# Gate rows of a mixture-of-experts stage made by three engines, copied tokens innermost, with tiles that share their first key

## The chip, the cores and the metric

The kernel runs on the 8 cores of one Trainium2 chip, each with its own program data and no exchange between cores. The metric is the time on the device, in microseconds, of the slowest core. All times are of whole executions; the profile is of one execution, and its rows are of core 7, the slowest core of that execution.

## The reference, cut to what matters

Two trunk layers (attention, retention and neighbourhood mixers), each followed by a retrieval of experts. Only the retrieval is touched:

```python
def peer(h, wq, subkeys, u_tab, v_tab):      # 8 heads, 128 keys per side, 16384 experts
    ...
        ids = jnp.take_along_axis(cidx, pos, axis=-1)   # first key * 128 + second key
        g = jax.nn.softmax(sc, axis=-1).astype(xt.dtype)
        ue = u_tab[ids]
        ve = v_tab[ids]
        a = jax.nn.gelu(jnp.einsum('thkd,td->thk', ue, xt))
        return jnp.einsum('thk,thkd->td', g * a, ve)
```

Each token picks 16 experts for each of 8 heads, so 128 slots. An expert is named by two keys from 0 to 127 and has a row of 1024 numbers in each of the tables `peer_u` and `peer_v`.

## The kernel before

In layer 0 the kernel does not gather. It computes all 16,384 experts for 256 tokens, one tile of 128 experts at a time, and multiplies each activation by a gate that is zero where a token has not picked the expert. In layer 1 each core gathers the rows of its own tokens (`gather_experts`); that part isn't touched.

**The gate-spreading stage**, `spread_gates` (L2095), turns the 128 slots of a token into a 128 by 128 table of gates. `b.slots` holds, slots on the partitions and tokens along the row, the gate (0), the first key (1), the second key (2) and the negatives of gate and first key (3, 4). For each token one matmul multiplies two tables with slots on the partitions: a row of the "first" table is the gate at the place of the slot's first key and zero elsewhere, a row of the "second" table is one at the place of the second key. Their product, 128 by 128, is the token's gates.

Tokens go in groups of four (`GROUP`), 64 groups in all (`NG`): 32 for each of the two tiles of 128 tokens. Two groups form a pair, which shares one buffer of two PSUM banks (`ps`, a ring of 4). The work of a pair:

- VectorE makes the second rows of the pair in one TENSOR_TENSOR of 128x1024 (L2205).
- The first rows of a group are four instructions of 128x128. VectorE makes them with a TENSOR_SCALAR, is_equal and then mult (L2217), or ScalarE makes them in two steps of four ACTIVATEs each (L2168: the distance to the key, L2173: Relu of gate minus gate times distance). `first_by_act` names ScalarE's groups, 5 of each 16 but for the last ones, 19 in all; VectorE has 45.
- TensorE multiplies, four matmuls for a group, in the order of the groups (L2152). It waits for the first rows from whoever makes them.
- ScalarE copies a pair from PSUM to the gate tile in SBUF (L2185), 128x1024 elements at once for the first 128 tokens, and in two parts (32 keys, 96 keys) for the second, as those go to two buffers. The gate tile is laid out [key, other key, token].

Rings hold it together: `R1` = 4 groups of VectorE's first rows, `R1A` = 2 of ScalarE's, `R2` = 4 groups of second rows. ScalarE makes the first rows of its group j+2 right after the copy of the pair with group j.

SyncE waits until 16 of the 32 pairs are copied, stores the gates of the first 128 tokens to HBM in four DMAs of 2 MB (`store_gates`, L2088), waits for all four to land (the loads go into the same SBUF), and then issues `first_loads`: for each of 5 ring places four loads of `peer_u` (L2245, 128 KB each) and one of `peer_v` (L2250, 512 KB), then 8 loads of gates (L2236). Then it waits for all 32 pairs, stores a first quarter of the second tile's gates (L2088 again), and the stage ends for all engines together (L2120 is the next stage's start on an engine).

**The expert stage**, `experts` (L2254), goes through 128 tiles e of 128 experts. VectorE turns the tile of `peer_u` in 32x32 blocks (L2350), ScalarE rounds it (L2312), VectorE forms the rest (L2355), TensorE multiplies it with the tokens (24 matmuls, `score`), ScalarE applies the Gelu (L2318), VectorE multiplies by the gates (L2365), both split the result (L2327, L2371) and the tile of `peer_v` (L2335, L2374), and TensorE adds the product to the sums (12 matmuls, `add`). L230 to L232 are the lines of the three products of a split multiplication in a helper. Before the first Gelu ScalarE waits until the first quarter of both tiles' gates lies in HBM. Tile e holds the experts whose **second** key is e: `load_u` and `load_v` read rows of 4 KB that lie 128 rows, 512 KB, apart. `load_u` brings each row in four pieces of 1 KB, so that 32x32 blocks turn it.

## Time and profile before

| | us |
|---|---|
| median of 3 runs | 2047.38 (2046.59 to 2054.67) |
| the profiled execution, its own time | 2042.59 |
| its span on the slowest core | 2040.8 |
| spans of the eight cores | 2022.5 to 2040.8 |
| gate spreading, first to last instruction of an engine (core 7) | 626.6 to 738.4 |
| expert stage of layer 0 (core 7) | 742.1 to 1479.2 |
| mean granted TensorE clock | 0.907 to 0.917 |

The span runs from the first to the last instruction of a core; the time of the same execution is 1.8 us longer. Busy shares over the whole span: TensorE's matmuls 83%, VectorE 68%, ScalarE 41%, GpSimd 14%. They average over stages of quite different kinds. The granted clock is a share of TensorE's full 2.4 GHz; 0.5 is its lower level of 1.2 GHz.

How rows of the trace are read: "L2185 ACT ACTIVATE gates_tile<-ps_gates 128x1024 f32<-128x1024 f32 x2" is the instruction of line 2185 on ScalarE (ACT), which writes gates_tile and reads ps_gates, twice in a row. PE is TensorE, PEld its loading of weights, DVE VectorE, POOL GpSimd, SPq SyncE's queue that issues DMAs. In brackets stands how long the engine had been idle before, and what ended that.

### The profile page before, as it was taken

What the parts mean: (1) busy time and instruction counts of PE and PEld (TensorE: products, weight loads), DVE (VectorE), ACT (ScalarE), POOL (GpSimd) and SP (SyncE); (2) the same over time, 40 slices, a digit from 0 to 9 for tenths busy, and PEclk for the clock granted to TensorE, in tenths of its full rate; (3) what the DMA queues carried; (4) which work ended last, traced back from release to release, by engine and by line L of the source; (5) the groups of instructions that cost most, each with busy time, mean ns of one, the idle gap of its engine ahead of it and who ended that gap; (6) DMA issues with size and microseconds to landing.
All of it is one profiled execution on the core that took longest, in us unless ns stands there. A gap on an engine that the chain in (4) does not pass through costs nothing. (4 is left out here: it accounts for less than half of the span.)

```text
span 2040.8 us, 24812 instructions; the slowest of 8 cores (2022.5 to 2040.8 us)
## 1 busy us (share of the span) xinstructions
PE 1685.1 (83%) x8860; PEld 1365.5 (67%) x8860; DVE 1380.7 (68%) x2343; ACT 837.9 (41%) x1250; POOL 283.9 (14%) x250
## 2 busy tenths in 40 slices
PE   2688877977885759999999999999989668637996
PEld 2466665766845649999999999999867556423332
DVE  5478654883898757777777777777656557594343
ACT  1222453423317964444455544455354356411000
POOL 0360020001500000000000000000023110135553
PEclk7799877997897879999999999999989969777998
DMA  9897324975620599999898888899176149407996
GB/s 260 199 290 232 92 94 136 311 254 93 148 93 1 149 203 255 248 242 242 207 211 217 210 211 210 210 211 215 54 227 206 48 155 310 167 0 223 319 338 205
DMA packets 264411, 392.74 MB, mean 192 GB/s; under 512 B 23937, under 2 KB 173729, under 8 KB 264161
## 3 DMA queue, kind: packets, MB, share of 16 engines
q1 hardware_dynamic: 215249, 319.27, 58.7%
q0 software_dynamic: 16400, 56.16, 8.7%
q10 hardware_dynamic: 32640, 15.74, 3.4%
q8 instruction: 71, 1.16, 0.3%
q14 instruction: 51, 0.42, 0.1%
HBM read 371.43 MB, written 21.71 MB: 193 GB/s over the span
## 5 line engine op out<-in xcount | busy, mean ns | idle before, releaser
L230 PE MATMUL ps_act<-h_hi,u_hi 128*128 128x256 f32 x1024 | 290.9, 284 | 18.3 <-DVE u_lo L2355 18.3
L244 ACT ACTIVATE w_high<-w_raw 128x2048 fp32r<-128x2048 f32 x93 | 177.7, 1914 | 284.6 <-PE proj_acc L232 154.8
L231 PE MATMUL ps_act<-h_lo,u_hi 128*128 128x256 f32 x1024 | 291.0, 284 | 0.0
L232 PE MATMUL ps_act<-h_hi,u_lo 128*128 128x256 f32 x1024 | 291.0, 284 | 0.0
L254 DVE TENSOR_TENSOR w_low<-w_raw,w_high 128x2048 fp32r<-128x2048 f32 x86 | 203.9, 2377 | 69.0 <-PE proj_acc L232 34.6
L230 PEld LDWEIGHTS ps_act<-h_hi,u_hi 128*128 128x128 f32 x1024 | 197.5, 193 | 23.6 <-DVE u_lo L2355 18.7
L2374 DVE TENSOR_TENSOR v_lo<-gates_tile,v_hi 128x1024 fp32r<-128x1024 f32 x128 | 156.9, 1225 | 80.6 <-ACT v_hi L2335 80.5
L254 POOL TENSOR_TENSOR w_low<-w_raw,w_high 128x2048 fp32r<-128x2048 f32 x7 | 33.7, 4815 | 1261.8 <-ACT w_high L244 1261.8
L230 PE MATMUL expert_acc<-v_hi,w_hi 128*128 128x512 f32 x512 | 200.9, 392 | 0.2 <-DVE v_lo L2374 0.2
L231 PEld LDWEIGHTS ps_act<-h_lo,u_hi 128*128 128x128 f32 x1024 | 197.6, 193 | 4.9
L231 PE MATMUL expert_acc<-v_lo,w_hi 128*128 128x512 f32 x512 | 200.7, 392 | 0.0
L232 PE MATMUL expert_acc<-v_hi,w_lo 128*128 128x512 f32 x512 | 199.2, 389 | 0.0
L232 PEld LDWEIGHTS ps_act<-h_hi,u_lo 128*128 128x128 f32 x1024 | 197.4, 193 | 0.0
L2350 DVE STREAM_TRANSPOSE gates_tile<-gates_tile 128x1024 f32<-128x1024 f32 x128 | 158.4, 1239 | 11.9 <-PEq L2120 9.1
L230 PE MATMUL proj_acc<-w_high,h_hi 128*128 128x512 f32 x296 | 123.5, 417 | 52.0 <-DVE w_low L254 35.0
L2355 DVE TENSOR_TENSOR u_lo<-gates_tile,u_hi 128x1024 fp32r<-128x1024 f32 x128 | 156.7, 1225 | 1.3 <-ACT u_hi L2312 1.0
L2312 ACT ACTIVATE u_hi<-gates_tile 128x1024 fp32r<-128x1024 f32 x128 | 134.8, 1053 | 5.1 <-DVE gates_tile L2350 5.0
L2335 ACT ACTIVATE v_hi<-gates_tile 128x1024 fp32r<-128x1024 f32 x128 | 135.4, 1058 | 2.5 <-issue 0.6
L2505 DVE CUSTOM_DVE_ANT_0 products<-u_rows,ps_token 128x1024 f32<-128x1024 f32 x52 | 63.5, 1222 | 107.5 <-DMA u_rows<-peer_u_in,expert_ids 104.7
L2327 ACT ACTIVATE w_hi<-gates_tile 128x256 fp32r<-128x256 f32 x128 | 53.4, 417 | 189.8 <-PE expert_acc L232 186.3
L232 PE MATMUL proj_acc<-w_high,h_lo 128*128 128x512 f32 x296 | 120.7, 408 | 0.0
L231 PE MATMUL proj_acc<-w_low,h_hi 128*128 128x512 f32 x296 | 120.4, 407 | 0.0
(367 smaller groups left out, 3396.2 us busy)
## 6 DMA issues: line engine op xcount, KB each, us to landing
w_raw<-w_in_in SPq DMA_DIRECT2D x64, 1024.0 KB, 9.3
gates_tile<-peer_u_in SPq DMA_DIRECT2D x512, 128.0 KB, 6.2
gates_tile<-peer_v_in SPq DMA_DIRECT2D x128, 512.0 KB, 6.9
late_rows<-w_mod_in SPq DMA_DIRECT2D x32, 512.0 KB
next_rows<-w_mod_in SPq DMA_DIRECT2D x32, 512.0 KB
gates_tile<-gate_scratch ACTq DMA_DIRECT2D x120, 128.0 KB, 6.7
w_raw<-w_branch_in SPq DMA_DIRECT2D x12, 1024.0 KB, 7.9
proj<-w_mod_in SPq DMA_DIRECT2D x16, 512.0 KB, 7.8
```

The lines of the kernel that those rows point to most:

```text
L230: pe.matmul(out, ah, bh, start=first, stop=False, skip_group_check=True)
L231: pe.matmul(out, ah, bl, start=False, stop=False, skip_group_check=True)
L232: return pe.matmul(out, al, bh, start=False, stop=last, skip_group_check=True)
L244: act.activation(b.whi[:, n % b.spl, :], b.wraw[:, raw, :], ACT.Copy).then_inc(high, 1)
L254: dve.tensor_tensor(b.wlo[:, n % b.low_spl, :], b.wraw[:, (n + first) % RAW, :], b.whi[:, n % b.spl, :].bitcast(F32), ALU.subtract).then_i ...
L2312: act.activation(uhi[:, e % 2, :], u_t[:, e % 2, :], ACT.Copy).then_inc(u_high, 1)
L2327: act.activation(whi[:, e % 2, :], wt[:, e % 2, :], ACT.Copy).then_inc(w_high, 1)
L2335: act.activation(vhi[:, e % 2, :], v[:, e % ROW_RING, :], ACT.Copy).then_inc(v_high, 1)
L2350: dve.transpose(u_t[:, e % 2, :].rearrange("p (k m c) -> p m k c", m=4, c=32), u[:, e % ROW_RING, :].rearrange("p (m k c) -> p m k c", m=4 ...
L2355: dve.tensor_tensor(ulo[:, e % 2, :], u_t[:, e % 2, :], uhi[:, e % 2, :].bitcast(F32), ALU.subtract)\
L2374: dve.tensor_tensor(vlo[:, e % 2, :], v[:, e % ROW_RING, :], vhi[:, e % 2, :].bitcast(F32), ALU.subtract).then_inc(v_low, 1)
L2505: dve.tensor_tensor_reduce(prod[:, :], u[:, t % RING, :], xb[:, t % 2].rearrange("p c n -> p (c n)"), 1.0, 0.0, ALU.mult, ALU.add, accum_o ...
```

## The change

First rows are now made by three engines. Of each 16 groups ScalarE makes 3 (g mod 16 in 3, 8, 13), GpSimd 3 (1, 5, 9) and VectorE 10; over the 64 groups that is 12, 12 and 40. GpSimd runs the same four TENSOR_SCALARs as VectorE, with a ring of 2 and a semaphore of its own. VectorE's ring shrinks from 4 to 3.

The matmul's two operands change places, so that the second key comes out on the partitions and the first key along the row. The copy out of PSUM walks the 8 tokens of the pair innermost: it reads PSUM at a step of 512 bytes and writes runs of 8 neighbouring words, where before it read PSUM in order and wrote at a step of 512 bytes. It moves as many elements in as many instructions.

A tile of experts is now the 128 experts with **first** key e. Its rows are neighbours in HBM: 512 KB in one piece. The DMAs have the same number, the same sizes of piece and the same places in SBUF.

```diff
--- before.py
+++ after.py
@@ -2102,22 +2102,42 @@
     PAIRS = NG // 2
     PS = 4
     QK = NK // 4
-    first_by_act = [g for g in range(NG) if g % 16 in (2, 5, 8, 11, 14) and g < NG - 2]
-    first_by_dve = [g for g in range(NG) if g not in first_by_act]
-
-    R1, R1A, R2 = 4, 2, 4
+    first_by_act = [g for g in range(NG) if g % 16 in (3, 8, 13) and g < NG - 2]
+    first_by_pool = [g for g in range(NG) if g % 16 in (1, 5, 9)]
+    first_by_dve = [g for g in range(NG) if g not in first_by_act and g not in first_by_pool]
+
+    R1, R1A, R1P, R2 = 3, 2, 2, 4
     with ExitStack() as ctx:
         hots = lambda name, n: ctx.enter_context(sbuf(nc, name, [P, n, GROUP, NK], F32))
         gm1_first = ctx.enter_context(sbuf(nc, "gates_tile_1_first", [P, QK, P], F32))
 
         kept_in = (((b.gm0, 0, NK),), ((gm1_first, 0, QK), (b.gm1, QK, NK)))
         away = ctx.enter_context(sbuf(nc, "distance", [P, GROUP, NK], F32))
-        first, first_act = hots("first_key", R1), hots("first_key_act", R1A)
+        first, first_act, first_pool = hots("first_key", R1), hots("first_key_act", R1A), hots("first_key_pool", R1P)
         second = hots("second_key", R2)
         ps = ctx.enter_context(psum(nc, "ps_gates", [P, PS, 2, 512], F32))
         iota = b.cst[:, C_IO:C_IO + NK]
-        with stage(nc, "first_made", "first_made_act", "second_made", "measured", "summed", "stored", "kept") as (
-                first_made, first_made_act, second_made, measured, summed, stored, kept), nc.Block() as block:
+        with stage(nc, "first_made", "first_made_act", "first_made_pool", "second_made", "measured", "summed", "stored",
+                   "kept") as (
+                first_made, first_made_act, first_made_pool, second_made, measured, summed, stored,
+                kept), nc.Block() as block:
+            def plain_first_rows(eng, rows, made, mine, ring, j):
+
+                g = mine[j]
+                if j >= ring:
+
+                    eng.wait_ge(summed, mine[j - ring] + 1)
+                for i in range(GROUP):
+                    n = g * GROUP + i
+                    last = eng.tensor_scalar(rows[:, j % ring, i, :], iota, b.slots[:, 1, n:n + 1],
+                                             b.slots[:, 0, n:n + 1], ALU.is_equal, ALU.mult)
+                last.then_inc(made, 1)
+
+            @block.gpsimd
+            def _(pool):
+                for j in range(len(first_by_pool)):
+                    plain_first_rows(pool, first_pool, first_made_pool, first_by_pool, R1P, j)
+
             @block.sync
             def _(sp):
                 sp.wait_ge(stored, PAIRS // 2)
@@ -2138,6 +2158,10 @@
                         j = first_by_act.index(g)
                         pe.wait_ge(first_made_act, j + 1)
                         one = first_act[:, j % R1A]
+                    elif g in first_by_pool:
+                        j = first_by_pool.index(g)
+                        pe.wait_ge(first_made_pool, j + 1)
+                        one = first_pool[:, j % R1P]
                     else:
                         j = first_by_dve.index(g)
                         pe.wait_ge(first_made, j + 1)
@@ -2149,7 +2173,7 @@
 
                         pe.wait_ge(stored, pair - PS + 1)
                     for i in range(GROUP):
-                        last = pe.matmul(ps[:, pair % PS, g % 2, i * NK:i * NK + NK], one[:, i, :], two[:, i, :],
+                        last = pe.matmul(ps[:, pair % PS, g % 2, i * NK:i * NK + NK], two[:, i, :], one[:, i, :],
                                          start=True, stop=True, skip_group_check=True)
                     last.then_inc(summed, 1)
 
@@ -2182,8 +2206,7 @@
                     act.wait_ge(summed, 2 * pair + 2)
                     src = ps[:, pair % PS].rearrange("p g (n i) -> p i (g n)", n=GROUP)
                     for gm, first_key, end in kept_in[t]:
-                        last = act.activation(gm[:, :, n:n + 2 * GROUP].rearrange("p i n -> p n i"),
-                                              src[:, first_key:end, :].rearrange("p i n -> p n i"), ACT.Copy)
+                        last = act.activation(gm[:, :, n:n + 2 * GROUP], src[:, first_key:end, :], ACT.Copy)
                     last.then_inc(stored, 1)
 
                     for j, before in enumerate(first_by_act[:-R1A]):
@@ -2207,22 +2230,11 @@
                                       b.slots[:, 2, start:start + 2 * GROUP].unsqueeze(2)
                                       .to_broadcast([P, 2 * GROUP, NK]), ALU.is_equal).then_inc(second_made, 1)
 
-                def first_rows(j):
-                    g = first_by_dve[j]
-                    if j >= R1:
-
-                        dve.wait_ge(summed, first_by_dve[j - R1] + 1)
-                    for i in range(GROUP):
-                        n = g * GROUP + i
-                        last = dve.tensor_scalar(first[:, j % R1, i, :], iota, b.slots[:, 1, n:n + 1],
-                                                 b.slots[:, 0, n:n + 1], ALU.is_equal, ALU.mult)
-                    last.then_inc(first_made, 1)
-
                 for g in range(NG):
                     if g % 2 == 0:
                         second_rows(g // 2)
                     if g in first_by_dve:
-                        first_rows(first_by_dve.index(g))
+                        plain_first_rows(dve, first, first_made, first_by_dve, R1, first_by_dve.index(g))
 
 
 def expert_rows(b):
@@ -2239,7 +2251,7 @@
 
 def load_u(b, a, l, eng, e, u_in):
 
-    src = a["peer_u"][l].rearrange("(m c e) (i n) -> e i c m n", e=NK, i=4, m=4)[e]
+    src = a["peer_u"][l].rearrange("(e m c) (i n) -> e i c m n", e=NK, i=4, m=4)[e]
     u = expert_rows(b)[0]
     for i in range(4):
         eng.dma_start(u[32 * i:32 * i + 32, e % ROW_RING, :].rearrange("p (m n) -> p m n", m=4), src[i])\
@@ -2247,7 +2259,7 @@
 
 
 def load_v(b, a, l, eng, e, v_in):
-    eng.dma_start(expert_rows(b)[1][:, e % ROW_RING, :], a["peer_v"][l].rearrange("(p i) d -> i p d", i=NK)[e])\
+    eng.dma_start(expert_rows(b)[1][:, e % ROW_RING, :], a["peer_v"][l].rearrange("(i p) d -> i p d", i=NK)[e])\
         .then_inc(v_in[e % ROW_RING], 16)
```

On ScalarE, at the start of the stage, before (distance and first_key_act are the two steps of first rows, gates_tile the copy of a pair):

```order
L2168 ACTIVATE distance<-cst,slots_t 128x128 x4
L2173 ACTIVATE first_key_act<-distance,slots_t 128x128 x4
L2168 ACTIVATE distance<-cst,slots_t 128x128 x4
L2173 ACTIVATE first_key_act<-distance,slots_t 128x128 x4
L2185 ACTIVATE gates_tile_5132<-ps_gates 128x8x128 x2
L2168 ACTIVATE distance<-cst,slots_t 128x128 x4
L2173 ACTIVATE first_key_act<-distance,slots_t 128x128 x4
L2185 ACTIVATE gates_tile_5132<-ps_gates 128x8x128
L2168 ACTIVATE distance<-cst,slots_t 128x128 x4
L2173 ACTIVATE first_key_act<-distance,slots_t 128x128 x4
L2185 ACTIVATE gates_tile_5132<-ps_gates 128x8x128 x2
L2168 ACTIVATE distance<-cst,slots_t 128x128 x4
```

And now:

```order
L2192 ACTIVATE distance<-cst,slots_t 128x128 x4
L2197 ACTIVATE first_key_act<-distance,slots_t 128x128 x4
L2192 ACTIVATE distance<-cst,slots_t 128x128 x4
L2197 ACTIVATE first_key_act<-distance,slots_t 128x128 x4
L2209 ACTIVATE gates_tile_5132<-ps_gates 128x128x8 x2
L2192 ACTIVATE distance<-cst,slots_t 128x128 x4
L2197 ACTIVATE first_key_act<-distance,slots_t 128x128 x4
L2209 ACTIVATE gates_tile_5132<-ps_gates 128x128x8 x3
L2192 ACTIVATE distance<-cst,slots_t 128x128 x4
L2197 ACTIVATE first_key_act<-distance,slots_t 128x128 x4
L2209 ACTIVATE gates_tile_5132<-ps_gates 128x128x8 x2
```

Over the 16 pairs of the first 128 tokens 11 sets of first rows stood ahead of the last copy, and now 8 do; the copies are as many and their shape is turned from 128x8x128 to 128x128x8.

On GpSimd, which had nothing between the end of the scores' stage (L1670, L1761) and layer 1 (L436), with the difference marked:

```order
 L1670 TENSOR_TENSOR column_equal<-column_equal,key_index_f 128x2048 x2
 L1761 UNCONDITIONAL_BRANCH
+L2136 UNCONDITIONAL_BRANCH
+L2132 TENSOR_SCALAR first_key_pool<-cst,slots_t 128x128 x48
+L2123 UNCONDITIONAL_BRANCH
 L436 UNCONDITIONAL_BRANCH
 L254 TENSOR_TENSOR w_low<-w_raw,w_high 128x2048
```

All 48 TENSOR_SCALARs stand in a block of their own, and no other work of GpSimd has moved.

## Rows read from the trace of the kernel before

**Rows 1.** The cores of the profiled execution: span, mean granted TensorE clock.

```profile
core 7: 2040.8 us, clock 0.907
```

**Rows 2.** Busy time by stretch, core 7; after the length PE, PEld, DVE, ACT, POOL; clock, DMA share, GB/s.

```profile
626.00:686.00 60.00, 43.45 (x280) 41.19 (x281) 47.48 (x119) 58.91 (x106) 0.00 (x0) 0.80 0.00 1
```

**Rows 3.** Groups by line, 620 to 780 us: busy us, mean ns | idle before, releaser.

```profile
L2152 PE MATMUL ps_gates<-second_key,first_key_act 128*128 128x128 f32 x152 | 25.9, 323 | 25.5 <-ACT first_key_act L2173 25.5
```

**Rows 4.** Order of time, 622 to 645 us: where the stage begins.

```profile
626.62 1.22 DVE L2205 TENSOR_TENSOR second_key<-cst,slots_t 128x1024 f32<-128x1024 f32 x1 [2.06 <-PEq L1761]
```

**Rows 5.** Order of time, SyncE's DMA queue, 680 to 800 us: start, length, what.

```profile
686.76 20.61 SPq L2088 DMA_DIRECT2D gate_scratch<-gates_tile  x4
718.60 3.08 SPq L2245 DMA_DIRECT2D gates_tile<-peer_u_in  x4
...
722.19 1.85 SPq L2245 DMA_DIRECT2D gates_tile<-peer_u_in  x4
...
734.08 6.43 SPq L2236 DMA_DIRECT2D gates_tile<-gate_scratch  x8
740.55 1.18 SPq L2088 DMA_DIRECT2D gate_scratch<-gates_tile_first  x1
```

**Rows 6.** Order of time, 740 to 761 us, where the expert stage begins.

```profile
745.79 0.58 PE L230 MATMUL ps_act<-h_hi,u_hi 128*128 128x256 f32 x1 [11.58 <-DVE u_lo L2355]
...
757.48 0.38 ACT L2318 ACTIVATE gates_tile<-ps_act 128x256 f32<-128x256 f32 x1 [5.57 <-DMA gate_scratch<-gates_tile_first]
...
760.12 0.58 PE L230 MATMUL ps_act<-h_hi,u_hi 128*128 128x256 f32 x1 [6.70 <-DVE u_lo L2355]
```

**Rows 7.** Order of time, TensorE, 1000 to 1012 us: two add(e) begin here.

```profile
1006.06 0.40 PE L230 MATMUL expert_acc<-v_hi,w_hi 128*128 128x512 f32 x1
...
1011.68 0.40 PE L230 MATMUL expert_acc<-v_hi,w_hi 128*128 128x512 f32 x1
```

**Rows 8.** Order of time, 645 to 660 us: the gate-spreading stage.

```profile
644.10 3.71 ACT L2185 ACTIVATE gates_tile<-ps_gates 128x1024 f32<-128x1024 f32 x2
...
645.64 1.22 DVE L2205 TENSOR_TENSOR second_key<-cst,slots_t 128x1024 f32<-128x1024 f32 x1
646.77 1.11 DVE L2217 TENSOR_SCALAR first_key<-cst,slots_t 128x128 f32<-128x128 f32 x4
647.61 1.23 ACT L2168 ACTIVATE distance<-cst,slots_t 128x128 f32<-128x128 f32 x4
647.80 1.23 DVE L2205 TENSOR_TENSOR second_key<-cst,slots_t 128x1024 f32<-128x1024 f32 x1
...
650.43 1.87 ACT L2185 ACTIVATE gates_tile<-ps_gates 128x1024 f32<-128x1024 f32 x1
...
650.58 2.08 PE L2152 MATMUL ps_gates<-second_key,first_key_act 128*128 128x128 f32 x8 [3.39 <-ACT first_key_act L2173]
```

**Rows 9.** ScalarE's groups by line and shape, whole span.

```profile
L1813 ACT ACTIVATE gates<-ps_slots 128x1024 f32<-128x1024 f32 x1 | 1.0, 1023 | 4.7 <-PE ps_slots L1889 4.7
```

**Rows 10.** GpSimd's groups by line and shape, whole span.

```profile
L1157 POOL TENSOR_TENSOR proj<-proj,ret_gain 128x128 f32<-128x128 f32 x8 | 3.8, 510 | 3.5 <-ACT proj L1126 3.5
L790 POOL TENSOR_SCALAR log_work<-log_work 128x8 f32<-128x8 f32 x14 | 3.7, 265 | 1.2
```

**Rows 11.** Order of time, 585 to 622 us: VectorE beside GpSimd.

```profile
586.32 0.29 DVE L1697 TENSOR_TENSOR exps<-best_sums 128x128 f32<-128x128 f32 x1
...
598.24 4.51 POOL L1670 TENSOR_TENSOR column_equal<-column_equal,key_index_f 128x2048 f32<-128x2048 f32 x1 [42.51 <-DVE column_equal L1719]
...
598.33 4.56 DVE L1697 TENSOR_TENSOR exps<-best_sums 128x128 f32<-128x128 f32 x1
```

**Rows 12.** Busy time by stretch, core 7, columns as in rows 2.

```profile
420.00:440.00 20.00, 17.67 (x77) 13.93 (x76) 16.37 (x12) 6.66 (x4) 0.00 (x0) 1.00 0.92 308
686.00:718.00 32.00, 20.94 (x149) 19.67 (x149) 25.44 (x66) 31.80 (x67) 0.00 (x0) 0.89 0.90 263
...
1000.00:1400.00 400.00, 400.00 (x2565) 365.05 (x2564) 306.63 (x357) 199.90 (x286) 0.00 (x0) 1.00 0.90 211
```

## Prediction

> **What bounds the kernel now.** I read the cores first. No core waits for another, and core 7 ends last [rows 1], so its times decide. The change touches two stages of it, the spreading of gates and the start of the expert stage, and the order of the rows that the whole expert stage loads.
>
> Then the busy time by stretch. From 626 to 686 us ScalarE is busy for 58.91 of 60 us, VectorE for 47.48, TensorE for 43.45 at a mean granted clock of 0.80 [rows 2]. So ScalarE sets the pace of the first 128 tokens. The groups by line agree: TensorE idles for 25.5 us until ScalarE's first rows are there [rows 3].
>
> Third, SyncE's queue, as it says what the stage's length is worth. The stage begins at 626.6 [rows 4]. SyncE's stores start at 686.76, when 16 pairs are copied; its loads start at 718.60, when the stores have landed, and its last store is issued at 740.55 [rows 5]. The end of the stage hangs on this chain: 60.2 us for the first half, 31.8 us for the stores, 22.0 us to issue 33 loads. The second half of the spreading lies beside it.
>
> Fourth, the begin of the expert stage. TensorE starts at 745.79. Then ScalarE's first Gelu waits until 757.48 for the quarter stored at 740.55, and TensorE goes on at 760.12 after 6.7 us of idleness [rows 6]. From there it doesn't pause: one expert tile takes 5.62 us (1006.06 to 1011.68) [rows 7]. All that comes later is moved as a block. The gain is thus what moves the restart at 760.12 forward.
>
> **The change part by part.** First the ledgers of the first half, engine by engine.
>
> *ScalarE.* A set of first rows takes from 647.61 to 650.43, 2.82 us, and two copies take from 644.10 to 647.61, 1.76 us each [rows 8]. Before there are 11 sets and 16 copies: 31.0 + 28.2 = 59.2 us, against 60.2 measured. Now there are 8 sets, 22.6 us. The price of the turned copy isn't in the trace. From below, a copy of 1024 elements that is in order on both sides takes 1.02 us [rows 9]; from above it takes 1.76 as now. Worse than now can't be excluded, since no row reads PSUM at a step. I take 1.3, nearer the ordered copy, as runs of 8 words replace the step of 512 bytes on the SBUF side. ScalarE then needs 22.6 + 16 x 1.3 = 43.4 us (38.9 to 50.8).
>
> *VectorE with GpSimd.* VectorE's second rows take 1.13 us (645.64 to 646.77), its four first rows 1.03 us (646.77 to 647.80) [rows 8]. For 16 pairs and 20 groups (22 before) that is 18.1 + 20.6 = 38.7 us. GpSimd makes 6 groups, 24 TENSOR_SCALARs of 128x128. Bounds for one are 0.27 us, the mean for 8 elements, and 0.51 us for a TENSOR_TENSOR of 128x128, which reads two inputs [rows 10]. I take 0.36, as it has one input and the full length: 8.6 us (6.5 to 12.2).
>
> That work is not free beside VectorE. At 598.33 VectorE started a TENSOR_TENSOR of 128x128. It takes 0.29 us alone (586.32), and here it took 4.56 us and ended only with GpSimd's instruction of 4.51 us [rows 11]. The two engines exclude each other there. So I add the ledgers instead of taking the longer one: 38.7 + 8.6 = 47.3 us, plus 2.5 us for the last group's matmuls and the last copy, 49.8 us (47.7 to 53.4).
>
> The Trainium skill (SBUF — State Buffer, Who interferes with whom) states that VectorE's TENSOR_TENSOR with two SBUF inputs excludes a GpSimd instruction that reads SBUF, and that a TENSOR_SCALAR in a two-port mode excludes any. By it both of VectorE's forms here exclude GpSimd's, which speaks against this change. The row of 4.56 us agrees for the first form, and no row read here shows the second.
>
> *TensorE.* Its 43.45 us of work in the first 60 us were 280 records at 8 for a group [rows 2]; 32 groups are then 39.7 us at a clock of 0.80, below the others. Four matmuls take 2.08 us in a stretch at the lower clock [rows 8], so 32 groups are 67 us if it stays there throughout: that is the engine which is late next. The exchange of its operands changes no shape and costs nothing. VectorE's ring of 3 costs nothing while VectorE is the slow one. GpSimd's new waits hold up nobody but TensorE, since its queue has nothing behind them in this stage.
>
> The first half thus falls from 60.2 to 49.8 us: **-10.4 us** (-6.8 to -12.5; with the copy at 1.76, ScalarE's 50.8 and its tail give -7.6).
>
> *The second half* has the same 47.3 us of VectorE and GpSimd. It ends near 626.6 + 2 x 47.3 + 4 = 725 us. SyncE's chain comes to 626.6 + 49.8 + 31.8 + 20 = 728. The cover is thus 3 us only: if the loads get faster than I think, the spreading itself is what is late next.
>
> *The loads.* The stores are untouched, 31.8 us stay. For the loads' rate rows give: in the expert stage 211 GB/s at a DMA share of 0.90, so 234 GB/s when full; stores of gates 263 at 0.90, so 292; loads of w_in 308 at 0.92, so 335 [rows 12]. Between 234 (no change) and 335 for the new order I take 260, nearer the same pieces of 1 KB and 4 KB. Issuing then takes 20 us instead of 22. Its floor is some 16 us: five times four loads in 1.85 us, as the fastest, where late ones take 3.08, and the gates' 8 loads in about 6 [rows 5]. So **-2 us** (0 to -6). The quarter lands 16.9 us after its issue (740.55 to 757.48), mostly behind the queue of loads ahead of it; a tenth faster makes **-1.8 us** (0 to -5). TensorE's first scores, done 6.7 us before 760.12, move with the stage's end and stay ahead of the quarter.
>
> In the steady stage a faster load is worth nothing: TensorE is busy for 400 of 400 us [rows 12].
>
> **Sum.** -10.4 - 2 - 1.8 = -14.2 us. Against the profiled execution's own time of 2042.6 that is 2028.4. The median of the runs is 4.8 us higher, and the comparison is made with medians, so I forecast 2047.4 - 14.2 = **2033 us**.
>
> **The rivals.**
>
> *More than that.* GpSimd fits into VectorE's gaps, the copy takes about 1 us, and the loads come at 290 or more. The first half is then 38.9 + 3 = 42 us, so -18, and the loads give -5: 2024. For it speaks that only one form of VectorE is shown to be excluded; against it that VectorE has few gaps where it sets the pace.
>
> *Much the same.* The exchange between two engines in short turns costs more than the sum, or the copy gains nothing, and the loads stay at 234. The first half then gives -3 to -7 and nothing follows: 2040 to 2044. Against it: ScalarE's three sets less are certain.
>
> The Trainium skill (DMA: Bandwidth & Descriptors, Latency and other measured facts) gives 207 GB/s for rows 512 KiB apart against 214 for a full rate, in copies of another kind. By it the loads would gain 3%, the two terms of the loads would be about 1 us together, and the sum 2036.
>
> *Slower.* With a tile in 512 KB of neighbouring rows, a core's 16 DMA engines read one narrow piece of HBM at once. One tile needs 1.18 MB in 5.62 us, 210 GB/s, and the full rate is 234 [rows 7, 12]. A fall of more than 10% makes the loads the bound for all 128 tiles: at 200 GB/s a tile takes 5.9 us, 128 x 0.28 = +36 us, less 10 gained: 2073. Nothing in the trace shows such a fall, but the margin is thin.
>
> *Not what it says.* GpSimd may lag so that TensorE waits for it. If each of its four instructions waits for one of VectorE's 1.13 us, a group takes 4 x (1.13 + 0.36) = 6 us, and six groups 36 us. That is below 47, so it hides.
>
> **How the numbers follow.** A measurement of this kernel can tell about 0.5%, 10 us, from no change; "faster" is below 2037.1. The forecast with its bounds (2028 to 2037) has 0.48, "more" (2020 to 2028) 0.18, "much the same" (2035 to 2047) 0.26, of which 0.04 lies below the bound, "slower" 0.08. So faster 0.70, same 0.22, slower 0.08. The range of 2020 to 2045 leaves out the slower case and the rims of the others.
>
> **What would show it.** SyncE's stores start near 676 instead of 687, its last store near 728, TensorE's restart near 746. ScalarE is no longer busy throughout the first half, VectorE is, with TENSOR_TENSORs well over 1.22 us where GpSimd runs. GpSimd's rows read 0.3 to 0.6 us, the copy's 1.0 to 1.5 us instead of 1.95. Loads run above 234 GB/s at a full share. I am wrong if VectorE's rows keep their lengths, if the copies are as long as before, if the stores start after 682, or if TensorE idles inside the expert stage after its restart.

## The result, and the profile after

The median of 15 runs is 2038.52 us for the change and 2054.67 for the kernel before in the same session; some runs of either fall into a slower state, and without those the medians are 2036.12 (13 runs) and 2049.14 (10 runs), and all ratios below are of such runs. The ratio is **0.9931 [0.9911, 0.995]**, about -14 us where -14.2 was forecast. A second session gave 0.9957 [0.9919, 0.9995], about -9. The profiled execution took 2027.23 us, with core 4 the last to end at 2025.7.

Busy time by stretch, core 4 of the change. After the length stand PE, PEld, DVE, ACT, POOL, the granted clock, DMA share and GB/s.

```profile
626.00:674.00 48.00, 38.45 (x272) 34.39 (x272) 43.96 (x106) 38.24 (x80) 39.52 (x32) 0.91 0.00 1
674.00:706.00 32.00, 27.84 (x210) 24.59 (x209) 31.58 (x77) 24.88 (x60) 21.19 (x16) 1.00 0.89 266
1000.00:1400.00 400.00, 400.00 (x2564) 365.07 (x2564) 306.63 (x357) 199.87 (x285) 0.00 (x0) 1.00 0.85 211
```

ScalarE was busy for 58.91 of 60 us [rows 2] and now is for 38.24 of 48. VectorE is the busiest, and in the second half it has hardly a gap (31.58 of 32). TensorE in the steady stage is as before [rows 12].

The groups by line, 620 to 780 us of the change:

```profile
L2132 POOL TENSOR_SCALAR first_key_pool<-cst,slots_t 128x128 f32<-128x128 f32 x48 | 60.7, 1278 | 20.7 <-PE ps_gates L2176 13.1 <-POOLq L1761 7.6
L2176 PE MATMUL ps_gates<-first_key,second_key 128*128 128x128 f32 x320 | 47.4, 294 | 14.1 <-DVE first_key L2132 13.5
L2228 DVE TENSOR_TENSOR second_key<-cst,slots_t 128x1024 f32<-128x1024 f32 x32 | 39.0, 1219 | 6.5 <-PE ps_gates L2176 4.2 <-PEq L1761 2.1
L2209 ACT ACTIVATE gates_tile<-ps_gates 128x1024 f32<-128x1024 f32 x16 | 16.1, 1015 | 9.0 <-PE ps_gates L2176 9.0
L2176 PE MATMUL ps_gates<-first_key_pool,second_key 128*128 128x128 f32 x96 | 13.7, 289 | 1.4 <-POOL first_key_pool L2132 1.4
```

Two rows of the same view of the kernel before:

```profile
L2152 PE MATMUL ps_gates<-second_key,first_key 128*128 128x128 f32 x360 | 54.7, 314 | 6.6 <-DVE first_key L2217 6.5
L2185 ACT ACTIVATE gates_tile<-ps_gates 128x1024 f32<-128x1024 f32 x16 | 30.1, 1947 | 0.4 <-PE ps_gates L2152 0.4
```

Three readings. The copy takes 1.015 us; before it was 1.947. TensorE waited 25.5 us for ScalarE [rows 3] and 6.5 for VectorE; now it waits 13.5 us for VectorE, 1.4 for GpSimd and not at all for ScalarE. And the row that the forecast's rule of exclusion rests on is unchanged: VectorE's second rows take 1.219 us (1.22 in rows 8), while GpSimd's instruction takes 1.278 us instead of the 0.36 that I took.

The instructions of GpSimd's tile in the change, with their durations as ns, minimum/median/maximum:

```profile
L2132 POOL TENSOR_SCALAR first_key_pool<-cst,slots_t x48: 790/867/2115, 626.1 to 699.0; 128x128 f32<-128x128 f32 x48
```

VectorE's first rows read 331/340/431 in the same view, its second rows 1209/1215/1276: in the whole stage none of the 32 was held up for an instruction of GpSimd. The order of time shows one of GpSimd's long ones at once, where the stage begins:

```profile
626.04 1.28 ACT L2192 ACTIVATE distance<-cst,slots_t 128x128 f32<-128x128 f32 x4 [0.28 <-PEq L1761]
626.06 1.23 DVE L2228 TENSOR_TENSOR second_key<-cst,slots_t 128x1024 f32<-128x1024 f32 x1 [2.07 <-PEq L1761]
626.08 2.12 POOL L2132 TENSOR_SCALAR first_key_pool<-cst,slots_t 128x128 f32<-128x128 f32 x1 [7.63 <-POOLq L1761]
...
631.88 2.08 PE L2176 MATMUL ps_gates<-first_key_pool,second_key 128*128 128x128 f32 x8 [1.44 <-POOL first_key_pool L2132]
...
634.00 1.23 DVE L2228 TENSOR_TENSOR second_key<-cst,slots_t 128x1024 f32<-128x1024 f32 x1 [3.52 <-PE ps_gates L2176]
```

VectorE's second rows and GpSimd's first row begin 0.02 us apart. VectorE's take 1.23 us as always, GpSimd's ends at 628.20, 0.91 us after VectorE's. So GpSimd waited. Its first group is the stage's second, and TensorE is ready before it: at 631.88 TensorE has waited 1.44 us, its matmuls of that group take another 2.08, and VectorE waits 3.52 us for them at 634.00, as they free its ring.

SyncE's queue of the change, which carried the argument of rows 5:

```profile
673.59 20.77 SPq L2088 DMA_DIRECT2D gate_scratch<-gates_tile  x4
704.48 2.36 SPq L2257 DMA_DIRECT2D gates_tile<-peer_u_in  x4
...
716.93 4.33 SPq L2248 DMA_DIRECT2D gates_tile<-gate_scratch  x8
721.30 0.70 SPq L2088 DMA_DIRECT2D gate_scratch<-gates_tile_first  x1
```

And the begin of the expert stage, as in rows 6:

```profile
726.10 0.58 PE L230 MATMUL ps_act<-h_hi,u_hi 128*128 128x256 f32 x1 [15.07 <-DVE u_lo L2367]
...
734.97 0.39 ACT L2330 ACTIVATE gates_tile<-ps_act 128x256 f32<-128x256 f32 x1 [2.38 <-DMA gate_scratch<-gates_tile_first]
...
737.61 0.58 PE L230 MATMUL ps_act<-h_hi,u_hi 128*128 128x256 f32 x1 [3.51 <-DVE u_lo L2367]
```

The chain is the same one, shorter in three of its four links: half 47.5 us (60.2), stores to first load 30.9 (31.8), loads to the quarter's store 16.8 (22.0), from there to the restart 16.3 (19.6).

One execution's slowest core isn't always the same, so for all kernels below I read these four stretches on each of the eight cores and took the median (us). "All" is from the begin of the spreading to TensorE's restart, "experts" from there to the end of the expert stage, "span" the median of the cores' spans.

```
kernel                  half  stores  loads  to restart   all   experts   span
before                  60.1   31.4   21.4      18.2     131.4   717.1   2033.2
change                  47.8   31.2   17.1      16.7     112.8   717.4   2019.7
change again (e9)       48.2   31.2   19.4      16.7     115.2   716.9   2016.7
e1 split only           54.5   32.0   20.4      18.3     125.0   717.2   2022.9
e2 copy only            47.7   31.4   21.1      18.7     119.2   717.1   2024.0
e3 tiles' rows only     60.3   30.9   19.8      15.8     126.9   716.9   2023.5
e8 all but the split    47.7   31.0   19.7      17.3     115.2   716.9   2014.0
e4 no GpSimd            49.5   31.0   19.9      16.4     116.8   716.9   2016.6
e5 GpSimd beside        50.3   31.0   18.9      16.0     116.0   716.9   2016.5
e7 nine for VectorE     42.4   31.9   17.5      17.0     108.8   717.2   2018.7
e12 the same again      42.6   32.1   18.2      16.5     109.2   717.2   2012.3
e11 level, no GpSimd    47.3   30.9   18.3      16.2     113.4   716.9   2014.5
```

The half repeats within 0.4 us between two runs of one kernel, the loads within 2.3. The span carries more than these stretches: the spreading begins anywhere from 617.9 to 628.1 us.

### The profile page after: what moved, and what is told of

Read it like the earlier page. It is cut to its first block and busy times, and to the rows that moved or that the text cites. A ratio compares the mean times of both kernels' runs of the same rounds, so it can differ in the third digit from the quotient of the medians.

```text
span 2025.7 us, 24778 instructions; the slowest of 8 cores (2005.6 to 2025.7 us)
## 1 busy us (share of the span) xinstructions
PE 1685.7 (83%) x8860; PEld 1366.1 (67%) x8860; DVE 1376.7 (68%) x2323; ACT 793.8 (39%) x1194; POOL 339.8 (17%) x298
## 5 line engine op out<-in xcount | busy, mean ns | idle before, releaser
L230 PE MATMUL ps_act<-h_hi,u_hi 128*128 128x256 f32 x1024 | 291.0, 284 | 18.6 <-DVE u_lo L2367 18.6
```

Source lines behind the costliest of these rows:

```text
L230: pe.matmul(out, ah, bh, start=first, stop=False, skip_group_check=True)
```

## The experiments

Where a diff below is shown, its minus side is the change (e1, e4, e5, e7, e11) or the kernel before (e2, e3), and its plus side the run; `...` marks what is left out.

**e1, the new division alone.** The copy, the operands' order and the tiles' rows are as before; GpSimd makes 3 groups of 16, ScalarE 3, VectorE 10.

```diff
-                        pe.matmul(..., two[:, i, :], one[:, i, :], ...)
+                        pe.matmul(..., one[:, i, :], two[:, i, :], ...)
-                        act.activation(gm[:, :, n:n + 2 * GROUP], src[:, first_key:end, :], ACT.Copy)
+                        act.activation(gm[...].rearrange("p i n -> p n i"), src[...].rearrange("p i n -> p n i"), ACT.Copy)
```

> Only the division of the first rows over three engines, with the old walk of the copy and the old tiles. Theory A (the prediction's: GpSimd's time adds to VectorE's ledger): VectorE and GpSimd 47.3 us, ScalarE 22.6 + 16 x 1.76 = 50.8 us plus a tail of 1.8, so the first half falls from 60.1 to about 52.6 us, and with it the total by some 7.5 us (ratio 0.9963). Theory B (GpSimd gives way to VectorE, and VectorE hardly pays): the same number for the half, since ScalarE's slow copies bound it either way, but VectorE's TENSOR_TENSORs keep their 1.22 us and GpSimd's TENSOR_SCALARs take 0.8 us and more. Both: the loads stay as before, 22 us from the first load to the quarter's store.

Measured: ratio 0.9991 [0.9966, 1.0017], half 54.5 us. The groups by line of e1:

```profile
L2132 POOL TENSOR_SCALAR first_key_pool<-cst,slots_t 128x128 f32<-128x128 f32 x48 | 61.0, 1282 | 21.5 <-PE ps_gates L2176 13.8 <-POOLq L1761 7.6
L2176 PE MATMUL ps_gates<-second_key,first_key 128*128 128x128 f32 x320 | 47.0, 295 | 19.0 <-DVE first_key L2132 12.1 <-ACT gates_tile_later L2209 5.1 <-ACT gates_tile L2209 1.4
L2209 ACT ACTIVATE gates_tile<-ps_gates 128x1024 f32<-128x1024 f32 x16 | 29.8, 1964 | 2.9 <-PE ps_gates L2176 2.9
```

While the copy is long, taking 3 sets from ScalarE gives 5.6 us of the half, and ScalarE is still the slow one: 8 sets and 16 copies of 1.76 us [rows 8] are 50.8 us, and it waited 2.9 us for TensorE. TensorE waited 6.5 us for a free PSUM buffer, 5.1 of them in the second half (gates_tile_later). GpSimd's rows are as long as in the change.

**e2, the copy's walk alone.**

```diff
-                        act.activation(gm[...].rearrange("p i n -> p n i"), src[...].rearrange("p i n -> p n i"), ACT.Copy)
+                        act.activation(gm[:, :, n:n + 2 * GROUP], src[:, first_key:end, :], ACT.Copy)
```

> Only the walk of the copy, tokens innermost. Both theories: the copy falls from 1.95 to 1.02 us as a row. ScalarE's ledger is 11 sets x 2.82 + 16 x 1.02 = 47.3 us, VectorE's 22 groups x 1.03 + 16 x 1.13 = 40.8 us. If the half is paced by ScalarE, it takes 48 to 49 us, which is all that the whole change reached (47.9 us): total -11 to -12 us (ratio 0.994). The rival (the copy matters only together with the division): the half stays above 52 us.

Measured: ratio 0.9956 [0.9924, 0.9988], half 47.7 us. In the groups by line of e2 the copy reads

```profile
L2185 ACT ACTIVATE gates_tile<-ps_gates 128x1024 f32<-128x1024 f32 x16 | 15.6, 1006 | 1.5 <-PE ps_gates L2152 1.5
```

So the walk alone gives the whole of the half's 12.3 us. Its ledger is ScalarE's old one with a new price: 11 x 2.82 + 16 x 1.02 = 47.3.

**e3, the tiles' rows alone** (a tile shares its first key; the matmuls' operands exchanged accordingly).

```diff
-    ... "(m c e) (i n) -> e i c m n" ... "(p i) d -> i p d", i=NK)[e]
+    ... "(e m c) (i n) -> e i c m n" ... "(i p) d -> i p d", i=NK)[e]
```

> Only tiles that share their first key: operands exchanged, rows of a tile neighbours in HBM; copy and division as before. Half 60 us as before. If the order of the rows in HBM makes the loads faster, the time from the first store to the quarter's store falls from 53.0 to about 49.3 us, from there to the restart from 18.2 to 16.7, and the expert stage's DMA share at 211 GB/s from 0.90 to 0.85: total -5 us (ratio 0.9975). If instead the loads profited from the earlier end of the spreading, nothing of this shows: total 0.

Measured: ratio 0.9997 [0.9973, 1.0021]; the whole time shows nothing. Its interval holds both no change and the 5 us that were expected. Of the stages the half is unchanged (60.3), the way from the quarter's store to the restart takes 2.4 us less, and the loads take 1.6 less, which is within the 2.3 by which they vary.

**e8, all but the division.** The change with the division of before: ScalarE 11 of the half's 32 groups, VectorE 21, GpSimd none.

> The whole change without the new division (5 groups of 16 by ScalarE, 11 by VectorE, none by GpSimd). If the division is worth something of its own, the half is clearly above the 47.9 us of the whole change. By ScalarE's ledger of 47.3 us plus 1 it is 48.5 us, and the total is that of the whole change within 1 us (-16 to -17 against before, ratio 0.992 to 0.993); the later half, with 8 sets and two-part copies, ends earlier than SyncE's chain in any case.

Measured: ratio 0.9924 [0.9892, 0.9956], half 47.7 us, begin to restart 115.2. Beside the change's 112.8 and 115.2 this leaves nothing that could be told for the division. Once the copy is short, ScalarE with its old 11 sets and VectorE in the new division give the same half.

**e4, no GpSimd**, its three groups to VectorE (ScalarE 3, VectorE 13 of 16).

```diff
-    first_by_pool = [g for g in range(NG) if g % 16 in (1, 5, 9)]
+    first_by_pool = []
```

> The change with GpSimd's three groups of 16 given to VectorE (ScalarE 3, VectorE 13). Both theories agree on VectorE's ledger without GpSimd beside it: 13 groups of 8 TENSOR_SCALARs at 129 ns (1.03 us) and 8 pairs at 1.13 us make 22.4 us per 16 groups against 20.0 in the profile of the change, so the first half takes 49 to 51 us. What the theories differ in is what lies between this run and the next. Theory A (the prediction's: GpSimd's and VectorE's times add): the changed kernel's half of 47.8 holds 8.6 us of GpSimd's time on VectorE, so that taking GpSimd away costs at most 1 us net, the half stays 47 to 49. Theory B (GpSimd gives way and VectorE hardly pays): the half grows by 4.8 us less what the start-up gives back, 49 to 51 us.

**e5, GpSimd beside it.** e4, and GpSimd makes 48 TENSOR_SCALARs that nobody waits for.

```diff
+                for n in range(48):
+                    last = pool.tensor_scalar(first_pool[:, n // 4 % 2, n % 4, :], iota, b.slots[:, 1, n:n + 1], ...)
```

> The run before with 48 unused TENSOR_SCALARs (128x128, two scalars by pointer) that GpSimd makes at the start of the first half, and that nobody waits for: the price of its presence alone. Theory A: VectorE loses GpSimd's own time, 48 at 265 to 510 ns each, 13 to 24 us of the half (with the prediction's 0.36, 17 us). Theory B: GpSimd's instructions stretch to 0.8 to 1.3 us while VectorE's keep within 5%, and the half grows by 1 to 2 us at most.

Measured: e4 0.992 [0.9885, 0.9956], half 49.5 us; e5 0.9969 [0.9918, 1.0021], half 50.3 us. Groups by line, first of e4, then of e5:

```profile
L2132 DVE TENSOR_SCALAR first_key<-cst,slots_t 128x128 f32<-128x128 f32 x208 | 55.9, 336 | 0.0
L2228 DVE TENSOR_TENSOR second_key<-cst,slots_t 128x1024 f32<-128x1024 f32 x32 | 38.9, 1214 | 2.8 <-PEq L1761 2.1 <-PE ps_gates L2176 0.7
```

```profile
L2139 POOL TENSOR_SCALAR first_key_pool<-cst,slots_t 128x128 f32<-128x128 f32 x48 | 60.0, 1262 | 8.1 <-POOLq L1761 7.6
L2132 DVE TENSOR_SCALAR first_key<-cst,slots_t 128x128 f32<-128x128 f32 x208 | 57.4, 352 | 0.0
L2232 DVE TENSOR_TENSOR second_key<-cst,slots_t 128x1024 f32<-128x1024 f32 x32 | 38.7, 1210 | 2.7 <-PEq L1761 2.1 <-PE ps_gates L2180 0.6
```

60 us of GpSimd's rows cost VectorE 1.5 us of its own over the stage and the half 0.8. Theory A, the forecast's, is refuted: it wanted 13 to 24 us. And e4's half is 1.3 to 1.7 us longer than the change's, as theory B had it. VectorE's ledger lost 6 x 1.03 = 6.2 us to GpSimd's groups, but the change wins only these 1.5. VectorE waits 4.2 us for TensorE in the change and 0.7 in e4; 2.8 of the difference lie at the begin (3.5 us against 0.7), where GpSimd's group is the second one. Some 1 us more is the price of GpSimd's presence.

**e7, nine of 16 groups for VectorE**: ScalarE gets a fourth, and GpSimd's come at 5, 9 and 13, not at 1.

```diff
-    first_by_act = [... if g % 16 in (3, 8, 13) ...]; first_by_pool = [... if g % 16 in (1, 5, 9)]
+    first_by_act = [... if g % 16 in (3, 7, 11, 15) ...]; first_by_pool = [... if g % 16 in (5, 9, 13)]
```

> The change with a fourth group of 16 for ScalarE (3, 7, 11, 15), GpSimd's at 5, 9, 13, and 9 for VectorE. If VectorE paces the half (20.0 us per 16 groups), one group less gives 18.9 us there and 4 x 2.82 + 8 x 1.02 = 19.4 us on ScalarE: the half becomes 45 to 46.5 us, since GpSimd's first group comes later as well and costs less at the start; the whole is 1 to 3 us shorter than the change. If TensorE at its granted clock paces it (38.4 us busy of 49 in the change), nothing changes: 47.5 to 48.

Measured: ratio 0.9925 [0.9891, 0.9958], half 42.4 us, begin to restart 108.8. The half came 3 us shorter than expected: I had carried the change's loss at the begin over, and here VectorE waits 0.6 us for TensorE instead of 4.2. VectorE's ledger is 18 x 1.03 + 16 x 1.13 = 36.6. ScalarE's is the longer one, and longer than I had counted. It works two groups ahead, so 9 sets of first rows, not 8, stand before its 16th copy: 9 x 2.82 + 16 x 1.02 = 41.7 us.

**e9, the change again**, for the time of its loads.

> The changed kernel itself, beside the others on one chip. If the 17.1 us from the first load to the quarter's store belongs to the change, it is seen here again (against 19.7 in the kernel that leaves only the division as it was); if it varies from run to run, this one shows 19 to 21 us. Its ratio to the kernel before again within 0.991 to 0.995.

Measured: ratio 0.9957 [0.9919, 0.9995], loads 19.4 us. The first run's 17.1 are thus within what one kernel varies by.

**e12, e7 again**, for its whole time.

> The split with 4 groups of 16 for ScalarE and 9 for VectorE again, for its time. Its stages gave 108.8 us from the begin of the spreading to TensorE's restart, against 112.8 and 115.2 in the two runs of the change, so 2017 to 2022 us where before is 2035 to 2040 in profiled executions: ratio 0.989 to 0.9925. If the ratio is above 0.994, the 4 to 6 us are lost somewhere behind the restart.

Measured: ratio **0.9895 [0.9872, 0.9917]**, half 42.6 us, begin to restart 109.2. From begin to restart this is 3.6 to 6.0 us faster than the change. In the whole time it is faster than the kernel before; that it is faster than the change too isn't settled, as the intervals overlap (the change's reaches down to 0.9911, and the same kernel gave 0.9925 as e7). Busy time by stretch of e12, and its copies in the groups by line: VectorE and ScalarE are both full, TensorE is next, and ScalarE waits 1.7 us for TensorE where the change has 9.0.

```profile
640.00:660.00 20.00, 17.89 (x141) 16.20 (x141) 20.00 (x47) 19.86 (x44) 17.26 (x13) 1.00 0.01 2
L2209 ACT ACTIVATE gates_tile<-ps_gates 128x1024 f32<-128x1024 f32 x16 | 15.5, 1009 | 1.7 <-PE ps_gates L2176 1.7
```

**e11, without GpSimd, meant to be level**: 9 of 32 groups for ScalarE, 23 for VectorE.

```diff
+    first_by_act = [g for g in range(NG) if g % 32 in (2, 5, 9, 12, 16, 19, 23, 26, 29) and g < NG - 2]
+    first_by_pool = []
```

> The change without GpSimd and with 9 of 32 groups for ScalarE and 23 for VectorE, where their ledgers are level: 9 x 2.82 + 16 x 1.02 = 41.7 us and 23 x 1.03 + 16 x 1.13 = 41.8. With the 4.6 us that the run without GpSimd had above its ledger the first half takes 46 to 47 us, that is 1 to 1.5 less than the change's 47.8 to 48.2, and GpSimd's part of the change is worth less than nothing. If it is 48.5 or more, GpSimd has earned its place in the change. By the theory that GpSimd gives way, the split with 9 groups for VectorE (42.4 us) stays ahead by 4.

Measured: ratio 0.9928 [0.9905, 0.995], half 47.3 us, begin to restart 113.4. The half is 0.3 us above what I expected, and 0.5 to 0.9 us below the change's. But the ledgers weren't level. The copies of e11:

```profile
L2209 ACT ACTIVATE gates_tile<-ps_gates 128x1024 f32<-128x1024 f32 x16 | 15.6, 1006 | 0.9 <-PE ps_gates L2176 0.8
```

ScalarE, two groups ahead, makes 11 sets before its 16th copy, not 9, which is 47.3 us by the prices above, and it hardly waits; VectorE's ledger is 41.8. So e11 is paced by ScalarE, as e2 and e8 are. With one group moved back to VectorE I estimate 24 x 1.03 + 16 x 1.13 = 42.8 us and e4's 4.6 above it, 47.4. The change's own division thus doesn't make GpSimd pay. e12's does by 4.7 us of the half (42.6 against 47.3), if the estimate holds that no division without GpSimd comes much below 47; only e4, e8 and e11 were run.

**e10, the prices alone.** Behind the last copy of e4, with TensorE idle and no other work on ScalarE, VectorE and GpSimd. The loads are under way beside the first three forms.

```diff
+                forms = [(first_pool[:, :, :, :], in_order),
+                         (flat.rearrange("p (k n) -> p k n", n=k2), by_key),
+                         (flat.rearrange("p (k n) -> p n k", n=k2), bank.rearrange("p g (n i) -> p (g n) i", n=GROUP)),
+                         (b.gm1[:, :, n:n + k2], src[:, QK:NK, :]),
+                         (b.gm1[:, :, n:n + k2].rearrange("p i n -> p n i"), src[:, QK:NK, :].rearrange("p i n -> p n i"))]
...
+                for n in range(72):
+                    last = pool.tensor_scalar(first_act[:, n % 8 // 4, n % 4, :], iota, b.slots[:, 1, n:n + 1], ...)
...
+                for m in range(10):
+                    dve.tensor_tensor(second[:, rows:rows + 2] ...)
+                for m in range(40):
+                    dve.tensor_scalar(first[:, m // 4 % 2, m % 4, :], ...)
```

> The kernel without GpSimd's groups, and behind its last copy, with nothing else in work, repeats that nobody uses: ScalarE copies a pair's 1024 elements from PSUM in five forms, four times each; GpSimd makes 8 TENSOR_SCALARs alone, then 64 more, while VectorE makes first 10 second rows and then 40 first rows. Copies: in order on both sides 1.02 us as in rows 9. If a step on either side costs, the form that reads at 512 bytes and writes in order takes about 2; if only SBUF's side with a step costs, it takes 1.0, and the form that reads in order and writes at 32 bytes takes 1.8 to 2. The turned copy of 768 again 0.80 and the old walk of 768 again 1.53. GpSimd and VectorE: theory A (they exclude each other, and both pay) has GpSimd's 128x128 below 0.5 us alone, and VectorE's TENSOR_SCALARs longer than 0.5 us beside it. Theory B has GpSimd at 0.8 us alone, so that its rate is its own and no wait; beside VectorE's second rows its instructions take 2 us (0.8 and one of 1.13 to 1.22 us), beside first rows 0.8 to 0.9; VectorE's keep 1.22 and 0.26 within 10%.

Groups by line and shape of e10, ScalarE, in four short windows one after the other: the second form (read at 512 bytes, written in order), the third (read in order, written at 32 bytes), the fourth (768 elements, the change's walk) and the fifth (the same 768, the walk of before).

```profile
L2236 ACT ACTIVATE first_key_pool<-ps_gates 128x1024 f32<-128x1024 f32 x4 | 4.1, 1023 | 0.1
...
L2236 ACT ACTIVATE first_key_pool<-ps_gates 128x1024 f32<-128x1024 f32 x4 | 8.1, 2028 | 0.1
...
L2236 ACT ACTIVATE gates_tile_later<-ps_gates 128x768 f32<-128x768 f32 x4 | 3.2, 810 | 0.1
...
L2236 ACT ACTIVATE gates_tile_later<-ps_gates 128x768 f32<-128x768 f32 x4 | 5.9, 1480 | 0.1
```

The first form, in order on both sides, is 1.023 us too. So the step of 512 bytes in PSUM costs nothing, and a step in SBUF about doubles the copy, at 32 bytes as at 512 (2.03 against 1.02, 1.48 against 0.81); runs of 8 words escape it.

Busy time by stretch of e10, the same columns as above: GpSimd with ScalarE, then beside VectorE's second rows, beside its first rows, and alone. The counts hold every instruction that touches the stretch.

```profile
719.00:725.00 6.00, 0.00 (x0) 0.00 (x0) 0.00 (x0) 5.84 (x6) 6.00 (x8) 0.61 1.06 248
725.50:736.50 11.00, 0.00 (x0) 0.00 (x0) 11.00 (x10) 10.78 (x8) 11.00 (x4) 0.50 1.13 297
737.00:747.50 10.50, 0.00 (x0) 0.00 (x0) 10.50 (x40) 8.74 (x8) 10.40 (x13) 0.50 0.07 21
748.00:785.00 37.00, 0.00 (x0) 0.00 (x0) 0.00 (x0) 0.00 (x0) 36.51 (x48) 0.50 0.00 0
```

Alone GpSimd makes the last 48 from 747.82 to 785.54, 0.79 us each. Beside VectorE's first rows it starts one every 0.85 us (12 from 737.62 to 747.82), and VectorE one every 0.27 instead of 0.26. Beside second rows that follow each other without a gap its rows start at 725.23, 729.14, 732.64 and 736.14, 3.64 us apart, and read up to 3.93 us; VectorE makes its 10 in 11.7 us, 1.17 each instead of 1.13. I had expected 2 us for GpSimd's there. It waits not for one instruction of VectorE's but for about three; why three, the trace doesn't show.

## Why the prediction came out, point by point

**The chain** was right. Stores, restart and all behind them moved as a block, and the expert stage took 716.9 to 717.4 us in all twelve executions of the table.

**ScalarE's term** was right within its bounds, with the copy's price at the lower one: 1.02 us, not 1.3. ScalarE needed 22.6 + 16 x 1.02 = 38.9 us, the lower end that was given.

**VectorE with GpSimd** is the step that failed, in its mechanism. The exclusion exists, but I let both pay for it. In e10, e5 and the change GpSimd pays: its instruction costs 0.79 us of its own (above my upper bound of 0.51) and stretches to 1.28 on average, while VectorE's second rows keep 1.22. That they keep it was one of the forecast's own signs of being wrong. The 8.6 us that I added to VectorE are about 1 (e5: 0.8). The row of 4.56 us [rows 11] misled me: there GpSimd's long instruction had begun 0.09 us before VectorE's, and VectorE had to wait for its end. I take it that the price depends on who comes first; no run here varied that order by itself.

That the half still fitted is luck, and two errors had to meet for it. With GpSimd's real price the forecast's own rule gives 38.7 + 24 x 0.79 + 2.5 = 60.2 us, no gain at all. And a term that I had at nothing took up part of the 8.6: the half is 47.8 us where 49.8 was forecast, and VectorE's ledger 38.7. Of the 9.1 between, 4.2 are VectorE's waits for TensorE, of which 3.5 are the one at 634.00 behind GpSimd's first group (e4 waits 0.7 in all), and about 1.3 are the longer work beside GpSimd. The last 3.5 lie behind VectorE's last row of the half, where I had 2.5 and where e4 has 3.8: besides the last matmuls and the last copy there is a set of first rows that ScalarE makes between its 15th and its 16th copy.

```profile
669.71 1.26 ACT L2192 ACTIVATE distance<-cst,slots_t 128x128 f32<-128x128 f32 x4
671.01 1.65 ACT L2197 ACTIVATE first_key_act<-distance,slots_t 128x128 f32<-128x128 f32 x4
672.56 1.01 ACT L2209 ACTIVATE gates_tile<-ps_gates 128x1024 f32<-128x1024 f32 x1
```

The last pair's matmuls had ended at 671.25, so this order costs 1.3 us of the half.

The Trainium skill (SBUF — State Buffer, Who interferes with whom), which was weighed there, states that a TENSOR_TENSOR of VectorE with two inputs in SBUF contends with a GpSimd instruction that reads SBUF; the trace agrees, with rows of GpSimd of 3.51 to 3.93 us beside VectorE's second rows. The forecast counted VectorE's TENSOR_SCALARs of 128x128 on fp32 among the excluding forms too; e10 shows no exclusion for them, 0.85 us against 0.79. Its rule for them is for a two-port mode, and no run shows in which mode they ran.

**TensorE** didn't bind in the half, but its lower clock showed: a group's four matmuls (8 records) take 2.08 us at 631.88 (granted clock 0.50 from 629 to 634 us, the level of 1.2 GHz) and 1.06 us at 635.28 (0.99 from 635 to 640). Over the stage's first 48 us it was granted 0.91, where the kernel before had 0.82.

**The second half** ended 8 us ahead of the quarter's store, not 3: at 713.2 against 721.3.

**The loads.** Issuing was forecast at -2 us and measured at -1.6 in e3, -2.0 and -4.3 in the two runs of the change. The nine executions with the new rows lie at 17.1 to 19.9 us, the three with the old ones at 20.4 to 21.4. The way to the restart was forecast at -1.8: 15.8 to 17.3 against 18.2 to 18.7. These are medians of eight cores; the loads of single cores overlap (16.2 to 23.2 us against 18.1 to 23.5). By the Trainium skill (DMA: Bandwidth & Descriptors, Latency and other measured facts), with its 207 and 214 GB/s, both together would be about 1 us, an estimate; e3's 4.0 is nearer the forecast's 3.8. That it is the rows' order in HBM which does it is shown by these two groups of medians, which don't overlap, and by e2, where the half is as short as in the change, the rows lie as before, and the loads (21.1) and the way (18.7) stay long; how the memory brings it about isn't shown.

**The sum by stages** is -18.6 and -16.2 us from begin to restart in the two runs, the whole time -14 and -9. The difference lies ahead of the spreading and behind the experts, where the kernels are alike and single executions vary by some us; the study didn't settle more. So the -14.2 agrees with the whole time, but the stretches that it was added up from gave 2.0 and 4.4 us more than forecast, 1.5 and 1.9 of them in the half: that the whole came so close is partly luck.

**The rivals.** "More than that" had it right that GpSimd's work costs VectorE little, but its half of 42 us was reached only by e7 and e12, with the groups divided anew. "Slower" would have shown in the expert stage: none of it. "Not what it says": TensorE waited 1.4 us for GpSimd in the whole stage, though VectorE's 3.5 us hang on that one wait. "Much the same" is true of one part. The division of the groups, the largest edit, is worth nothing that could be measured once the copy is short (e8 against the change); alone it is worth 5.6 us of a half (e1), and these don't add to the copy's 12.4 (e2).

## What to carry to other kernels

Before moving work between engines, ask which side of a copy has the step: here a walk that writes runs of 8 words gave the whole gain of the half, and the new division of the work over three engines added nothing to it. When an engine's instruction gets cheaper, level the ledgers again: the change's division leaves 5 us of the half on the table. Count in what an engine makes ahead: two sets more than its groups were 5.6 us of ScalarE's ledger in e11. And give the slow helper its first piece late: in e7, where GpSimd starts with the sixth group and not the second, VectorE's wait at the begin is 0.6 us instead of 3.5.

## What the hardware showed that I had not expected

- ScalarE from PSUM to SBUF, 1024 fp32 elements per partition: 1.02 us read and written in order, 1.02 read at 512 bytes, 2.03 written at 32 bytes, 1.95 at 512 bytes, 1.02 for runs of 8 words at 512 bytes.
- The exclusion of VectorE and GpSimd is not even-handed. In e10 VectorE's TENSOR_TENSORs of 1.13 us kept 97% of their rate beside a GpSimd queue that was never empty, and GpSimd fell to about a fifth of its own (0.79 to 3.64 us each).
- A GpSimd TENSOR_SCALAR of 128x128 with two scalars by pointer takes 0.79 us alone, against 0.26 on VectorE; the 0.27 us of its 128x8 [rows 10] gave no hint of the price of the length.
